# Window attention and step sizes in a two-layer hybrid encoder: a new order on TensorE

**Trace summary.** How to read it: one execution, slowest core, us unless ns; L and a number is a source line. 1 busy time by engine, 2 the same in 40 slices (tenths; PEclk the granted TensorE clock), 3 DMA queues, 4 the chain that set the end, 5 groups by cost and what they waited for, 6 DMA issues and landing times.

```text
span 1183.9 us, 14458 instructions
## 1 busy us (share of the span) xinstructions
PE 1123.6 (95%) x5590; PEld 888.9 (75%) x5590; DVE 877.2 (74%) x1243; ACT 653.1 (55%) x875; POOL 71.3 (6%) x67
## 2 busy tenths in 40 slices
PE   5999999999999999999989999999999999999996
PEld 4889977788787676777767899667878776777765
DVE  4747796566876678998886488866659756899987
ACT  3343555555462477778443453655645516777863
POOL 3000000011200000001110000001212000000010
PEclk9999999999999999999999998999999999999998
DMA  8643343234452389997564425334336434899951
GB/s 309 211 157 108 122 165 135 79 143 143 154 194 101 132 319 357 376 365 288 164 190 159 154 86 193 121 114 143 109 106 213 153 130 164 344 362 368 370 184 71
DMA packets 79273, 229.50 MB, mean 194 GB/s; under 512 B 6304, under 2 KB 8736, under 8 KB 66912
## 3 DMA queue, kind: packets, MB, share of 16 engines
q1 hardware_dynamic: 76224, 219.90, 50.9%
q0 software_dynamic: 2688, 7.17, 2.1%
q10 hardware_dynamic: 288, 1.43, 0.3%
HBM read 227.43 MB, written 1.05 MB: 193 GB/s over the span
## 4 chain that ended last, share of the span: by engine, by line
PE 86%; ACT 5%; DVE 5%; DMA 3%; issue 1%; SPq 0%; DVEq 0%; ACTq 0%
PE bank L632 22%; PE bank L633 22%; PE bank L636 21%; PE bank L705 3%; PE bank L711 3%; PE bank L708 3%; ACT weight_hi L1210 2%; PE bank L766 2%; DVE weight_lo L1655 1%; PE bank L625 1%; PE bank L823 1%; PE bank L741 1%; PE bank L1007 1%; PE bank L946 1%; ACT L1182 1%
## 5 line engine op out<-in xcount | busy, mean ns | idle before, releaser
L1655 DVE TENSOR_TENSOR weight_lo<-ring,weight_hi 128x1024 fp32r<-128x1024 f32 x382 | 453.6, 1222 | 187.9 <-ACT weight_hi L1210 181.7
L1210 ACT ACTIVATE weight_hi<-ring 128x1024 fp32r<-128x1024 f32 x384 | 396.8, 1057 | 319.2 <-PE bank L633 218.3
L636 PE MATMUL bank<-weight_lo,hT 128*128 128x512 f32 (+1 forms) x576 | 226.7, 394 | 0.0
L632 PE MATMUL bank<-weight_hi,hT_lo 128*128 128x512 f32 x448 | 183.1, 409 | 11.8 <-DVE rt L1783 4.6
L633 PE MATMUL bank<-weight_hi,hT 128*128 128x512 f32 x448 | 179.6, 401 | 0.0
L636 PEld LDWEIGHTS bank<-weight_lo,hT 128*128 128x128 f32 x576 | 112.4, 195 | 26.0
L632 PEld LDWEIGHTS bank<-weight_hi,hT_lo 128*128 128x128 f32 x448 | 85.6, 191 | 35.8 <-issue 10.1
L632 PE MATMUL bank<-weight_hi,hS_lo 128*96 128x512 f32 x256 | 102.9, 402 | 2.7 <-DVE hS_lo L2051 2.3
L633 PE MATMUL bank<-weight_hi,hS 128*96 128x512 f32 x256 | 101.1, 395 | 0.0
L636 PE MATMUL bank<-weight_lo,hS 128*96 128x512 f32 x256 | 100.5, 393 | 0.0
L633 PEld LDWEIGHTS bank<-weight_hi,hT 128*128 128x128 f32 x448 | 85.7, 191 | 19.3
(11 more groups left out here) (287 smaller groups left out, 1872.2 us busy)
## 6 DMA issues: line engine op xcount, KB each, us to landing
ring<-in_w_in SPq DMA_DIRECT2D x68, 1024.0 KB, 7.4
ring<-in_exp_w_gate SPq DMA_DIRECT2D x32, 1024.0 KB, 4.8
ring<-in_exp_w_up SPq DMA_DIRECT2D x32, 1024.0 KB, 7.0
ring<-in_exp_w_down SPq DMA_DIRECT2D x32, 1024.0 KB, 6.2
ring<-in_w_branch SPq DMA_DIRECT2D x24, 1024.0 KB, 6.4
ring<-in_w_out SPq DMA_DIRECT2D x8, 1024.0 KB, 6.2
ring<-in_ple_w_gate SPq DMA_DIRECT2D x8, 1024.0 KB, 6.2
lnp<-in_ln_g POOLq DMA_DIRECT2D x6, 512.0 KB, 4.4
```

The lines of the kernel that those rows point to most:

```text
L632: start = mm(out_, reduced(al), reduced(bh), start=first, stop=False)
L636: return start, mm(out_, reduced(ah), reduced(bl), start=False, stop=last)
L1210: nc.scalar.activation(reduced(hi), whole, ACT.Copy).then_inc(piece_rounded, 1)
L1655: V.tensor_tensor(reduced(lo), whole, hi, ALU.subtract).then_inc(remainder_ready["dve"], 1)
```

**Starting point.**

| | before |
|---|---|
| median of three runs | 1191.14 us |
| the profiled execution, its own time | 1186.01 us |
| its span | 1183.9 us |
| PE busy | 1123.6 us (95%) |
| DVE busy | 877.2 us (74%) |
| ACT busy | 653.1 us (55%) |
| PE's share of the chain that ended last | 86% |
| ACT, DVE, DMA in that chain | 5%, 5%, 3% |
| granted TensorE clock | 0.986 |

**Reference program.**

```python
u = h @ w_in
z, xbc, dt_raw, q, k, v, pu, gate_logits = _split(u, IN_SIZES)
...
qb = q.reshape(bsz, nc, CHUNK, ATTN_KV_HEADS, r, ATTN_HEAD_DIM)
kb, vb = band(k), band(v)      # own chunk and the previous one
...
scores = jnp.einsum('bcqgrd,bckgd->bcgrqk', qb, kb).astype(jnp.float32) * (ATTN_HEAD_DIM ** -0.5)
...
m = jnp.maximum(jnp.max(scores, axis=-1, keepdims=True), sink)
e = jnp.exp(scores - m)
probs = e / (jnp.sum(e, axis=-1, keepdims=True) + jnp.exp(sink - m))
out = jnp.einsum('bcgrqk,bckgd->bcqgrd', probs.astype(vb.dtype), vb)
...
dt = jax.nn.softplus(dt_raw.astype(f32) + dt_bias.astype(f32))
```

**Change tried.**

- `scores`: two banks are filled in turn, so consecutive matmuls take their 64 contraction rows from the lower and upper half of the partitions by turns.
- `probs_transposes`, `t` = 1: each chunk's 64 rows by its own 128 keys are transposed, 16 small ones of 64 columns, halves of the rows by turns, into two banks (four before).
- `values`: four matmuls of 256 columns a round (two or four of 512 before), the two key heads writing the lower and upper 64 PSUM partitions by turns. `vmid`, a copy of the values of the middle two chunks, is written by one VectorE copy a tile; the zero fill of the first 64 columns is gone.
- `dt`: the weights are the stationary operand, 24 matmuls of 256 columns for 48 of 16; ScalarE evicts, two small transposes turn the result back.
- The rounds' TensorE work stands between quarters of the products, and ScalarE's and VectorE's programs are reordered. `tokens` takes a function that it calls after each quarter.

```diff
-    job("dt", 2)
+    job("dtT", 2)
+    job("dt", 3)
     pair("g_pool0", 0)
     for r, fill in enumerate(("g_pool1", "b_pool0", "b_pool1", "z0")):
         pair(fill, (r + 1) % 2)
         nb = 2 if r % 2 == 0 else 4
-        for b in range(nb):
-            job(("PT", r, b), 4 + b)
         for g in range(2):
-            job(("PV", r, g), 4 + 2 * (r % 2 == 0) + g)
+            job(("PT", r, g), 4 + g)
+        for g in range(2):
+            job(("PV", r, g), 6 + g)
...
+        vmid = P1[:, 0:KV_HEADS, 0:HD]
...
-        PTs = pts_cb[:, :].rearrange("p (a b i q) -> p a b i q", a=2, b=2, i=4)
+        PTs = pts_cb[:, :].rearrange("p (a g n) -> p a g n", a=2, g=2)
...
-                def tokens(name, unit, lhs):
+                def tokens(name, unit, lhs, then=None):
...
+                        if then is not None:
+                            then(i)
...
-                    for b in range(8 // per):
-                        pe.wait_ge(*free(("scores", r, b), L))
+                    for b0 in range(0, 8 // per, 2):
+                        for b in (b0, b0 + 1):
+                            pe.wait_ge(*free(("scores", r, b), L))
                         for i in range(per):
-                            head = 8 * half + (2 * i + b if t == 0 else 4 * (b // 2) + 2 * i + b % 2)
-                            q0 = HD * (head % 2)
-                            if t == 0:
-                                o = ps(("scores", r, b))[:, i * P:(i + 1) * P]
-                                keys = slice(0, P)
-                            else:
-                                o = ps(("scores", r, b))[:, i * 256:i * 256 + 192]
-                                keys = slice(CHUNK, SEQ)
-                            last = mm(o, qT[q0:q0 + HD, head // 2, t * P:(t + 1) * P],
-                                      kT[q0:q0 + HD, head // 4, keys], start=True, stop=True)
-                        done(last, ("scores", r, b))
+                            for b in (b0, b0 + 1):
+                                head = 8 * half + (2 * i + b if t == 0 else 4 * (b // 2) + 2 * i + b % 2)
+                                q0 = HD * (head % 2)
+                                if t == 0:
+                                    o = ps(("scores", r, b))[:, i * P:(i + 1) * P]
+                                    keys = slice(0, P)
+                                else:
+                                    o = ps(("scores", r, b))[:, i * 256:i * 256 + 192]
+                                    keys = slice(CHUNK, SEQ)
+                                last = mm(o, qT[q0:q0 + HD, head // 2, t * P:(t + 1) * P],
+                                          kT[q0:q0 + HD, head // 4, keys], start=True, stop=True)
+                                if i == per - 1:
+                                    done(last, ("scores", r, b))
                 def probs_transposes(r):
                     t, half = ROUNDS[r]
                     pe.wait_ge(probs_ready, L * 4 + (r + 1))
-                    for b in range(2 if t == 0 else 4):
-                        name = ("PT", r, b)
-                        pe.wait_ge(*free(name, L))
-                        for i in range(4):
-                            src = P0[:, 4 * b + i, :] if t == 0 else \
-                                P1[:, 4 * (b // 2) + i, (b % 2) * P:(b % 2 + 1) * P]
-                            last = tr(ps(name)[:, i * P:(i + 1) * P], src, ident)
-                        done(last, name)
+                    if t == 0:
+                        for g in range(2):
+                            name = ("PT", r, g)
+                            pe.wait_ge(*free(name, L))
+                            for i in range(4):
+                                last = tr(ps(name)[:, i * P:(i + 1) * P], P0[:, 4 * g + i, :], ident)
+                            done(last, name)
+                        return
+                    for c in range(2):
+                        pe.wait_ge(*free(("PT", r, c), L))
+                    for n in range(8):
+                        for c in range(2):
+                            rows_ = slice(c * CHUNK, (c + 1) * CHUNK)
+                            last = tr(ps(("PT", r, c))[:, n * CHUNK:(n + 1) * CHUNK],
+                                      P1[rows_, n, (c + 1) * CHUNK:(c + 3) * CHUNK], ident[rows_, rows_])
+                            if n == 7:
+                                done(last, ("PT", r, c))
                 def values(r):
                     t, half = ROUNDS[r]
                     for g in range(2):
-                        name = ("PV", r, g)
-                        kv = 2 * half + g
-                        pe.wait_ge(*free(name, L))
-                        for kb in range(t + 1):
-                            b = g if t == 0 else 2 * g + kb
-                            pe.wait_ge(*taken(("PT", r, b), L))
-                            last = mm(ps(name)[0:HD, :], vv[:, kb, kv * HD:(kv + 1) * HD],
-                                      PTs[:, b // 2, b % 2, :, :].rearrange("p a b -> p (a b)") if t else
-                                      PTs[:, 0, b, :, :].rearrange("p a b -> p (a b)"),
-                                      start=kb == 0, stop=kb == t)
-                        done(last, name)
+                        pe.wait_ge(*free(("PV", r, g), L))
+                    for c in range(2):
+                        cols = slice(c * 4 * CHUNK, (c + 1) * 4 * CHUNK)
+                        for g in range(2):
+                            kv = 2 * half + g
+                            if t == 0 and c == 0:
+                                pe.wait_ge(*taken(("PT", r, g), L))
+                            if t == 1 and g == 0:
+                                pe.wait_ge(*taken(("PT", r, c), L))
+                            keys = vmid[:, kv, :] if t > c else vv[:, t, kv * HD:(kv + 1) * HD]
+                            probs = PTs[:, r % 2, g, cols] if t == 0 else                                 PTs[:, r % 2, c, g * 4 * CHUNK:(g + 1) * 4 * CHUNK]
+                            last = mm(ps(("PV", r, g))[g * HD:(g + 1) * HD, cols], keys, probs, start=True, stop=True)
+                            if c == 1:
+                                done(last, ("PV", r, g))
...
-                pe.wait_ge(*free("dt", L))
-                for t in range(TT):
-                    for k in range(KT):
-                        cols = slice(t * P, (t + 1) * P)
-                        start, last = product(ps("dt")[:, t * 16:(t + 1) * 16], (hT[:, k, cols], hT_lo[:, k, cols]),
-                                              (dt_hi[:, k, :], dt_lo[:, k, :]), k == 0, k == KT - 1, False)
-                        if t + k == 0:
-                            start.then_inc(unit_free, 1)
-                done(last, "dt")
+                pe.wait_ge(*free("dtT", L))
+                for k in range(KT):
+                    start, last = product(ps("dtT")[0:SSD_HEADS, 0:SEQ], (dt_hi[:, k, :], dt_lo[:, k, :]),
+                                          (hT[:, k, :], hT_lo[:, k, :]), k == 0, k == KT - 1, False)
+                    if k == 0:
+                        start.then_inc(unit_free, 1)
+                done(last, "dtT")
+                def dt_transposes():
+                    pe.wait_ge(*taken("dtT", L))
+                    pe.wait_ge(*free("dt", L))
+                    for t in range(TT):
+                        last = tr(ps("dt")[:, t * SSD_HEADS:(t + 1) * SSD_HEADS], dtT[:, t * P:(t + 1) * P],
+                                  ident[0:SSD_HEADS, 0:SSD_HEADS])
+                    done(last, "dt")
+                def after_g_pool1(i):
+                    if i == 3:
+                        probs_transposes(0)
+                def after_b_pool0(i):
+                    if i == 0:
+                        values(0)
+                    if i == 1:
+                        scores(2)
+                    if i == 2:
+                        probs_transposes(1)
+                    if i == 3:
+                        values(1)
+                def after_b_pool1(i):
+                    if i == 0:
+                        scores(3)
+                    if i == 2:
+                        probs_transposes(2)
+                    if i == 3:
+                        values(2)
+                def after_z0(i):
+                    if i == 1:
+                        probs_transposes(3)
+                    if i == 2:
+                        values(3)
+                        pe.wait_ge(dA_ready, L + 1)
+                        pe.wait_ge(*free("dsum", L))
+                        mm(ps("dsum")[:, 0:16], after, dA[:, 0, :], start=True, stop=True)
+                        done(mm(ps("dsum")[:, 16:32], upto, dA[:, 1, :], start=True, stop=True), "dsum")
+                tokens("g_pool0", ("gate", 4), h2, lambda i: dt_transposes() if i == 0 else None)
+                tokens("g_pool1", ("gate", 5), h2, after_g_pool1)
                 pe.wait_ge(*taken(("mixed", 3), L))
```

(103 more changed lines are left out.)

**Estimate beforehand.** TensorE was taken to bound the kernel where the change acts. Gains of 11.9 us a layer, less 3 for the woven order, gave net 9 a layer, 18 in all: 1173 us, between 1161 and 1184.

**After the run.** Change in run time: -3.2%.

The changed kernel takes 1152.2 us (median of four runs, 1150.93 to 1155.58) for 1191.29 us of the kernel before: a ratio of 0.9676, 95% interval 0.9643 to 0.9709. The profiled execution of the changed kernel took 1155.58 us, its span is 1153.6 us.

The account below looks back on a forecast made before the run.

Parts of the forecast that it names:

- Whatever TensorE is spared moves the rest of the layer forward: In the changed stage TensorE is busy nearly throughout with short waits, so time saved on it was taken as time gained.
- The cost of the weave: In the woven rounds TensorE's in-order queue stops for late exponentials or normalisation: a loss of 3 us a layer.
- Step sizes: The `dt` product: 48 instructions at 5.4 us become 24 of 256 columns and two transposes at about 3.3, saving 2.
- Values: Value matmuls, a layer: 4,096 columns against 6,144 save 3.7 us; half the possible overlap of the key heads saves 1.8.
- Transposes: The transposes of the probabilities: perhaps 0.3 us a layer saved.
- Scores: Score matmuls, 8.4 us a layer: alternating row halves overlap them but weight loads remain; a quarter, 2.1 us, saved.
- Waits: TensorE's waits for the step sizes' bank (2.3 us a layer) and evicted probabilities (1.2): 2 us taken as gone.

**Why the prediction was too cautious, and where it was wrong.**

**The cause of the 39 us.** TensorE, which sets the pace of the stage, does that stage's small work in fewer and partly overlapping passes, loses no clock in the step-size product, and no longer waits for the bank and the evictions there. With the new forms alone, in the old order of all three engines, the kernel took 1178.5 us, 8.6 less than the kernel before measured beside it (ratio 0.9913). With the new order on top the ratio is 0.9676, so the order adds about 28 us. In the first layer's trace the stage from the first scores to the transposes behind the last round took 141.9 us before, 136.4 with the forms alone and 121.9 with both; in the second layer 141.9, 135.7 and 121.9. The stages' 40.1 us cover the 39. All the old forms in the new order were not run together, so what the order is worth without the forms is open.

**"Whatever TensorE is spared moves the rest of the layer forward" held only by the new order.** With the new forms in the old order it is untrue up to the first round's transposes: that stretch took 85.00 us with the old forms and 85.01 with the new. VectorE frees the step sizes' bank after a convolution and four remainders, 73.5 us into the stage with the old forms and 71.6 with the new; TensorE's wait grew from 2.28 to 5.80 us, and the clock was at its half level for some 4 us after it. With VectorE's and ScalarE's order changed too (on VectorE the second round's scores earlier, the step sizes read after two of the four remainders, 64.3 us into the stage) the stretch fell to 76.74 us. VectorE's order is the likelier cause, by its rows; the two were not changed apart. With TensorE's program alone unwoven the stretch stayed at 76.76 us, so these 8.3 us a layer need no weaving. Most of them need the form as well: in the new order with the old step-size product the stretch took 82.03 us.

**The cost of the weave, 3 us a layer, had the wrong sign.** The forecast feared that TensorE would stop for late probabilities. The changed kernel's list of waits has no such line. What the weave costs is that the three interrupted products take 35.2 for 33.8 us in a layer, 1.4 us. The Trainium skill (TensorEngine Tiling (Array Packing), Key Properties) says that changing the tiling mode drains the engine. No run here shows that cost by itself: the second matmul of a product follows the first after 0.34 us when 64-row or 64-column ones stood before it (178.43 to 178.77 us), after 0.31 us behind 128x128 transposes, which use the whole array as the product does, and after 0.23 us within a product. What the weave gives is more: the stretch behind the first transposes took 51.34 us with the new forms and all three programs in the old order, and 45.14 woven, where TensorE has a quarter of a product to do while ScalarE evicts. Unwoven it waited 0.6 to 1.0 us in each of four rounds, 1.4 for the decay's exponentials and 0.85 for a bank of the scores. The kernel before waited 0.6 us in two of the rounds only, as its longer transposes hid part of an eviction.

**The terms of the sum, a layer.** In parentheses what was forecast.
- Step sizes 3.5 us (2), and a further 2.0 us of the next product (not forecast). The forecast priced the old form at 0.11 us an instruction, which held for its first part only: from 146.2 us on the clock was at the half level and an instruction took 0.21 us, and the product behind it took 13.3 us for 11.3. At 0.11 us throughout the saving would have been 2.3 us, near the forecast's 2; the other 3.2 us a layer are the clock. The forecast had read no granted clock there; this step is missing from it. With the old product put back alone the clock fell to 0.51 again, and the kernel took 1165.0 us; the stage grew by 5.2 us a layer.
- Values 6.8 us (5.5). 4,096 instead of 6,144 columns is right, and the two heads run nearly wholly side by side, not half so: with both on the same column half a round took 1.88 for 1.01 us.
- Transposes 2.9 us (0.3), the largest miss in proportion: the second tile's fell from 1.84 to 0.64 us twice a layer, with 64 rows and 64 columns in each instead of 128, and neighbours overlapping; without alternation they took 0.95.
- Scores 1.9 us (2.1): right in size, and in part by luck. The alternation of rows is worth about 2 us a layer, transposes included; it took both rounds of 128-key scores from 1.64 to 1.09 us. Half of the term, the fourth round's 192-key scores (2.42 to 1.50 us), comes of the order: they took 1.60 us without alternation, but 2.63 us with the new forms in the old order, 0.85 of it a wait for a bank.
- Waits 4.3 us (2): 2.28 for the step sizes' bank, 1.23 for evicted probabilities, and 0.77 around the two matmuls of the decay's sums.
- Against it, for the weave, 1.4 us (3).

That is 3.5 + 2.0 + 6.8 + 2.9 + 1.9 + 4.3 - 1.4 = 20.0 us a layer for 8.9 forecast. Of the 11.1 us missed, the waits and the weave are 3.9, the step sizes with the clock 3.5, the transposes 2.6 and the values 1.3, with the scores 0.2 the other way. These are shares read off one trace in the new order; in the old order some of them turn into waits, as said above.

**What to carry to other kernels.**

When work on the engine that sets the pace gets shorter, ask first who frees the bank or buffer that it reaches earlier; if that engine's program stays as it is, the gain becomes a wait, and the wait can cost the clock as well. Short matmuls followed by an eviction belong between pieces of a long product, with the evicting engine's program put in the same order; with TensorE unwoven and the others woven the stretch of the rounds took 54.8 us, with all three unwoven 51.3, with all three woven 45.1. Read the granted clock of the very stretch before you price an instruction by the spacing of its neighbours.

**What the runs showed of the hardware.**

- Matmuls with 64 output columns on the two halves of the array ran in pairs, 6 to 7 ns apart when neighbours in the program, and still 13 to 14 ns apart when they stood four passes apart; on the same half the passes started 215 to 216 ns apart. The same was seen for row halves in part: the kernel before, which filled bank after bank, already started some of its 192-key scores in pairs, 13 to 14 ns apart.
- A product whose matmuls move 16 columns each, with TensorE recorded as busy throughout, stood ahead of a fall of the granted clock from 1.00 to its half level: in the kernel before the product began at 142.26 us and the half level lasted from 146.2 to 153.0 us; with that product put back alone the clock was 0.51 from 145 to 152 us. With the turned product, of 256 columns each, the clock stayed at 1.00.
- Half-clock stretches also come and go elsewhere: the changed kernel's profile has one at 282.7 to 289.5 us, and that of the kernel with both heads on one half has none there, and its span is 1151.8 us, below the changed kernel's 1153.6, in spite of the longer stage. Across executions of the kernel before the mean granted clock went from 0.980 to 0.989. A difference of 2 us between two single executions says little.
